# Converting weight loads on GpSimd, and a new order of front, convolution and end, in a hybrid attention and convolution layer

## The chip, the cores and the metric

The kernel runs on the 8 cores of one Trainium2 chip. Each core computes half of one sequence: 2048 of the 4096 tokens of one of four batches. The cores exchange nothing while they run. The metric is the time of the slowest core, in microseconds (us) on the device.

## The reference, cut to what matters

One decoder layer with a model width of 1024:

```python
xn = rms_norm(h, g_mix_norm)                       # rows of 1024
q, k, v, u = split(xn @ w_in)                      # 512, 512, 512, 1024 columns
attn = moba_attention(rope(q), rope(k), v)         # 8 heads of 64; own block of 256 and the 3 best past blocks
a, gte = split(u + b_glu); c = a * sigmoid(gte)
c = causal_depthwise_conv(c, w_dw, 31) + b_dw      # 512 channels, 31 taps
conv = swish(layer_norm(c, g_conv_ln, b_conv_ln))
h = h + concat([attn, conv]) @ w_out
hn = rms_norm(h, g_mlp_norm)
h = h + square(relu(hn @ w_mlp_in)) @ w_mlp_out    # 4096 hidden columns
return rms_norm(h, g_final)
```

## The kernel before

All engines follow one list, `slots`. Slot after slot, each engine's program goes through the same items and does those that are its own, so the place of an item in the list is its place in the queue of its engine; semaphores carry what has to wait. The engines are TensorE (PE), VectorE (DVE), ScalarE (ACT), GpSimd (POOL) and SyncE (SP), which issues nearly all loads and stores. One big SBUF tensor, `BIG`, holds nearly everything, so it stands on both sides of most rows of the profile.

**Front.** The first slot (line 401 on) is a list written out by hand: tiles of x are loaded (`ldx`), squared and scaled (`sq`, `sc`), transposed on PE (`tr`), and w_in is loaded and converted (`ldw`, `cw`). Projection jobs (`jp`, `job`; PE lines 657 and 662) then make V, K, Q and the two halves of the gated unit (`g` and `a`). For each of 16 pieces of the gated unit DVE transposes the piece into `hTt` (L1184), GpSimd rearranges it into `hTp` (`hp`, L1371), and SP writes it to the scratch memory `h_scratch` (`hw`, L1499). `hTt` is a single buffer, so the next transposition waits for GpSimd; `hTp` has two, so GpSimd waits for the write of two pieces before.

**Attention.** 288 units follow, one slot each, in four chunks of 512 tokens, eight heads each. A unit is two score matmuls (L601), one exponential on ACT (L870) and two matmuls with V (L624). Into the slots of the first three chunks the projection of the next chunk is spread. The last chunk has 120 units, 15 a head, and begins at slot `E0`.

**Convolution.** `at(k, ...)` puts items behind unit k of the last chunk. SP loads the taps in eight pieces (`wt`), GpSimd converts each to bf16 (`wb`, L1395), DVE copies them into the diagonal blocks `BD` (`bd`, L1050), which were zeroed first (`bz`, L1041), and rearranges the rows (`hc`, L1059 and L1064). PE does the convolution of 16 units in three pieces each (`cp`, `cp`, `cv`, L698 and L699) in slots 14 to 54; DVE adds the bias (L1080), forms the sums for the LayerNorm (`s1` L1086, `sqy`, `s2` L1090), PE sums over the channels (`mom`, `lnx`), GpSimd takes a power (`lnr`, L1399), DVE normalises (`ls`, `ln`, L1114 to L1129), ACT takes tanh (`th`, L849) and DVE multiplies (`co`, L1136). The loads of w_out (`wol`) are staged by SP and converted by GpSimd (`woc`, L1405), while GpSimd also does the last multiplication of the attention (`fin`, L1384).

**Output projection.** 16 tiles of 128 tokens, 16 matmuls each (L742), DVE adds the row of x (L1252), ACT squares with a sum (L900), GpSimd forms the inverse root (L1426, L1428), DVE scales the row to `hn` (L1259), and a transposing DMA that ACT issues (L907) writes it into the columns that the MLP reads. The weight of this norm, `g_mlp`, is not applied here: it multiplies the rows of w_mlp_in when they are converted.

**MLP.** 32 items, eight blocks `fb` of 512 hidden columns times four groups `tc` of 512 tokens. An item is 32 matmuls up (L759) and 32 down (L778), with relu on ACT (L915), the square on DVE (L1267) and the sum on DVE (L1319). The weights of the next block come as four SP loads of 1 MB of f32 into two stages (`stage`), and ACT and DVE convert half each (`cast_act`, L888 and L891; `cast_dve`, L1243 and L1246) between the items.

**End.** In the last block each tile's sum of squares (`a_ssq`, L947) and inverse root follow its last addition, DVE scales the row with `gfin` (`finish`, L1271), and SP stores it (L1630, the last tile in halves L1634). In item 30 DVE calls `finish(i - 2)` ahead of `up_dve(31, [ti])` and of the addition. ACT does the relu of item 31 for one group behind each sum of squares.

## Time and profile before

| | |
|---|---|
| three runs | 1081.38, 1082.54 (the median), 1094.81 us |
| the profiled execution | 1082.24 us |
| its span, slowest core (core 7) | 1080.7 us |
| the other cores | 1073.8 to 1080.3 us |
| busy: PE, DVE, ACT, POOL | 1011.0 (94%), 619.9 (57%), 522.3 (48%), 151.5 us (14%) |

Busy is the time in which an engine works on an instruction; a wait for a semaphore is not busy. All rows below are of core 7. In a row of a timeline the time in brackets is how long the engine stood idle before the instruction, and behind the arrow stands the engine, or the DMA, that ended that wait. An x and a number is a count of instructions; a time in front of a count is that of all of them together. SPq and ACTq rows are the issuing of DMAs, from the queues of SP and ACT.

### The profile page before, as it was taken

How to read it: one execution, taken by the hardware profiler on the slowest of the kernel's cores; microseconds unless marked ns; L12 is line 12 of the kernel's file. 1: busy time of each engine (PE TensorE's matmuls, PEld its weight loads, DVE VectorE, ACT ScalarE, POOL GpSimd, SP SyncE). 2: the span in 40 equal slices, each digit the busy share in tenths (PEclk: the TensorE clock that was granted, in tenths of full speed). 3: DMA queues.
4: the chain of work that ended last, by engine and by line, in shares of the span. 5: the costliest groups of instructions: out<-in, count | busy, mean ns of one | idle time of the engine just before them, and what ended most of it. 6: DMA issues, size and time to landing. Idle time of an engine off the chain costs nothing.

```text
span 1080.7 us, 17738 instructions; the slowest of 8 cores (1073.8 to 1080.7 us)
## 1 busy us (share of the span) xinstructions
PE 1011.0 (94%) x5362; PEld 475.4 (44%) x5362; DVE 619.9 (57%) x982; ACT 522.3 (48%) x697; POOL 151.5 (14%) x222
## 2 busy tenths in 40 slices
PE   3987989999999999899889999999999999999995
PEld 2443444454444454454334444444444444444442
DVE  2674446426432233699945656565656565656587
ACT  4643346566766768788983432222222222222143
POOL 2122014103210030401531200000000000000023
PEclk9998999999999999999999999999999999999999
DMA  8987344315422212634487943131313131312034
GB/s 265 315 222 217 99 118 106 117 61 142 112 73 74 51 46 59 209 101 119 115 275 163 222 89 114 38 117 40 117 40 117 39 118 39 117 40 79 1 131 181
DMA packets 71403, 126.95 MB, mean 117 GB/s; under 512 B 24048, under 2 KB 36976, under 8 KB 70768
## 3 DMA queue, kind: packets, MB, share of 16 engines
q1 hardware_dynamic: 54128, 121.57, 36.6%
q10 hardware_dynamic: 17184, 4.25, 2.8%
...
## 4 chain that ended last, share of the span: by engine, by line
PE 75%; DMA 7%; DVE 6%; issue 5%; ACT 3%; POOL 1%; SPq 1%; ACTq 0%; DVEq 0%; POOLq 0%
PE ps_JB L759 19%; PE ps_SA L778 19%; PE ps_SA L601 9%; PE ps_JB L662 9%; PE ps_OB L624 7%; PE ps_JB L657 4%; DMA sb_BIG<-sb_BIG 2%; ACT sb_BIG L870 2%; DMA sb_BIG<-x_loc 2%; PE ps_SA L742 2%; PE ps_JB L624 1%; PE ps_TB L635 1%; DVE sb_BIG L1319 1%; PE ps_SA L657 1%; PE ps_SA L662 1%
## 5 line engine op out<-in xcount | busy, mean ns | idle before, releaser
L870 ACT ACTIVATE sb_BIG<-ps_SA 128x1024 bf16<-128x1024 f32 (+1 forms) x288 | 278.3, 998 | 67.5 <-PE ps_SA L601 49.8
L778 PE MATMUL ps_SA<-sb_BIG 128*128 128x512 bf16 x1024 | 227.6, 379 | 3.6 <-DVE sb_BIG L1319 1.8
L759 PE MATMUL ps_JB<-sb_BIG 128*128 128x512 bf16 x1024 | 226.9, 379 | 1.2 <-ACT sb_BIG L915 1.2
L915 ACT ACTIVATE sb_BIG<-ps_JB 128x512 f32<-128x512 f32 x128 | 76.1, 596 | 300.3 <-PE ps_JB L759 296.8
L601 PE MATMUL ps_SA<-sb_BIG 80*128 80x512 bf16 (+3 forms) x640 | 176.8, 357 | 12.3 <-ACT sb_BIG L870 10.0
L1319 DVE TENSOR_TENSOR sb_BIG<-ps_SA,sb_BIG 128x1024 f32<-128x1024 f32 x128 | 156.5, 1224 | 53.3 <-PE ps_SA L778 53.0
L759 PEld LDWEIGHTS ps_JB<-sb_BIG 128*128 128x128 bf16 x1024 | 100.0, 98 | 122.5 <-issue 2.1
L1267 DVE TENSOR_TENSOR sb_BIG<-sb_BIG 128x512 bf16<-128x512 f32 x128 | 88.4, 692 | 114.2 <-ACT sb_BIG L915 114.0
L778 PEld LDWEIGHTS ps_SA<-sb_BIG 128*128 128x128 bf16 x1024 | 96.8, 98 | 128.9 <-issue 23.4
L662 PE MATMUL ps_JB<-sb_BIG 128*128 128x512 bf16 x544 | 135.3, 382 | 6.4 <-DVE sb_BIG L1180 3.4
L624 PE MATMUL ps_OB<-sb_BIG 128*128 128x512 bf16 (+3 forms) x512 | 133.2, 350 | 3.5 <-DVE sb_BIG L1219 3.2
L601 PEld LDWEIGHTS ps_SA<-sb_BIG 80*128 80x128 bf16 x640 | 56.2, 98 | 84.8 <-issue 50.2
L662 PEld LDWEIGHTS ps_JB<-sb_BIG 128*128 128x128 bf16 x544 | 51.8, 97 | 66.8 <-issue 10.9
L1426 POOL TENSOR_SCALAR sb_st<-sb_st 128x1 f32<-128x1 f32 x32 | 9.4, 293 | 483.7 <-ACT sb_BIG L947 427.6
L624 PEld LDWEIGHTS ps_OB<-sb_BIG 128*128 128x128 bf16 x512 | 46.8, 98 | 48.6 <-issue 9.6
L742 PE MATMUL ps_SA<-sb_BIG 128*128 128x512 bf16 x256 | 55.6, 379 | 0.6 <-DVE sb_BIG L1252 0.6
L657 PE MATMUL ps_JB<-sb_BIG 128*128 128x512 bf16 x208 | 53.9, 391 | 1.8 <-DVE sb_BIG L979 1.8
L1219 DVE COPY sb_BIG<-ps_OB 128x512 f32<-128x512 f32 x28 | 19.3, 690 | 53.6 <-PE ps_OB L624 53.6
L1349 POOL TENSOR_SCALAR sb_st<-sb_st 128x1 f32<-128x1 f32 x34 | 8.2, 242 | 273.1 <-ACT sb_BIG L811 272.0
L811 ACT ACTIVATE sb_BIG<-sb_BIG 128x1024 bf16<-128x1024 f32 x34 | 35.8, 1053 | 16.1 <-DMA sb_BIG<-x_loc 15.6
L1384 POOL TENSOR_TENSOR sb_BIG<-sb_BIG 64x512 bf16<-64x512 f32 x28 | 39.3, 1405 | 29.4 <-DMA sb_BIG<-r_scratch 22.3
L963 DVE TENSOR_SCALAR sb_BIG<-sb_BIG,sb_st 128x1024 bf16<-128x1024 f32 x34 | 28.4, 836 | 18.9 <-POOL sb_st L1351 18.9
...
## 6 DMA issues: line engine op xcount, KB each, us to landing
sb_BIG<-w_m SPq DMA_DIRECT2D x32, 1024.0 KB, 5.3
...
sb_BIG<-w_in SPq DMA_DIRECT2D x10, 1024.0 KB, 13.7
...
```

What stands on the lines that cost most here:

```text
L601: ins = pe.matmul(SA[wi % 2][:, col:col + w], lhsT=KA[0:80, n % 2, kt * 128:(kt + 1) * 128], rhs=QP[0:80, c % 2, h, q0:q0 + w], start=True ...
L624: ins = pe.matmul(ob[:, q0:q0 + w], lhsT=VF[:, v0:v0 + 128], rhs=PTb[:, wi % 3, col:col + w], start=(g == 0 and pi == 0), stop=(g == nu - ...
L657: ins = pe.matmul(b, lhsT=xnT[:, p % 2, k, 128 * idx:128 * (idx + 1)], rhs=WIN[:, k, 1024:1536], start=(k == 0), stop=(k == 7))
L662: ins = pe.matmul(b, lhsT=WIN[:, k, w0:w0 + 128], rhs=xnT[:, p % 2, k, :], start=(k == 0), stop=(k == 7))
L742: ins = pe.matmul(SA[i % 2][:, half * 512:(half + 1) * 512], lhsT=MIX[:, k, 128 * i:128 * (i + 1)], rhs=WO[:, k, half * 512:(half + 1) * 5 ...
L759: ins = pe.matmul(JB[ft % 2][:], lhsT=W1B[fb % 2][:, k, ft * 128:(ft + 1) * 128], rhs=HN[:, k, 512 * tc:512 * (tc + 1)], start=(k == 0), s ...
L778: ins = pe.matmul(SA[ti % 2][:, half * 512:(half + 1) * 512], lhsT=FF[:, ii % 2, ft, 128 * ti:128 * (ti + 1)], rhs=W2B[:, fb % 2, ft, half ...
L870: a_exp.on(act.activation(out=PTb[:, wi % 3, 0:w], in_=SA[wi % 2][:, 0:w], func=AF.Exp, scale=0.125))
L915: a_rl.on(act.activation(out=rl[:, ft % 2, :], in_=JB[ft % 2][:], func=AF.Relu))
L1267: v_ff.on(dve.tensor_tensor(out=FF[:, ii % 2, ft, :], in0=rl[:, ft % 2, :], in1=rl[:, ft % 2, :], op=ALU.mult))
L1319: v_acc.on(dve.tensor_tensor(out=H1[i], in0=SA[ti % 2][:], in1=H1[i], op=ALU.add))
L1384: p_fin.on(pool.tensor_tensor(out=MX[r0:r0 + 64, h // 2, 512 * c:512 * (c + 1)], in0=un[r0:r0 + 64, un_slot(n), :], in1=rbc[r0:r0 + 64, q ...
```

## The change

- **Front.** Of the writes of `hTp`, the first four (`hw` 0 to 3) are issued by ACT, and `hw` 0, 1 and 3 stand elsewhere in the list. `hTt` has two buffers. The two small tensors `biasb` and `biasT` share one place.
- **Taps.** DMAs of GpSimd that convert f32 to bf16 load the taps into six buffers, from slot E0-6 on; `wb` is gone. `bz`, the first `bd` and the first `hc` stand before E0.
- **Convolution.** The pieces are spread over slots 2 to 60; the LayerNorm's sums, `mom` (now in two parts), `lnm` to `ln` move. `th` for the first two channel groups stand at slots 89 to 99; for the last two, four halves of `th` and `co` stand behind the last unit. `co` goes in halves.
- **w_out and the first block of w_mlp_in.** Converting DMAs of GpSimd (`wol`, `w1k`) in slots 66 to 108; `woc` is gone. Loads of x for the addition (`h1`) move.
- **Norm's weight.** A table `gmlp` (128x1024 f32) is loaded, and the row is scaled by the inverse root and by it in one instruction in `scale_hn`.
- **Output projection.** Tiles 0 and 1 do their attention half of the sum first, then wait for six halves of `co`; tile 8 waits for all eight.
- **MLP.** No casts on ACT or DVE. Twelve converting DMAs of GpSimd a block (8 pieces of w_mlp_in of 128x512, 4 of w_mlp_out of 128x1024), issued from the loop that forms the inverse roots: the second half of block 0 ahead of `no == 10`, the other blocks ahead of `no == 16`.
- **End.** `finish` leaves item 30's front; relu runs one group ahead on ACT; tiles 10 and 12 are multiplied by `gfin` on GpSimd and scaled on ACT; tile 11 is finished in halves, tile 15 added and squared in halves.

The core of the diff:

```diff
-            ... job_half(0, 1, "a", 1), ("bt", 0), ("sc", 11), ("hw", 0), job_half(1, 1, "a", 1), ("hp", 1),
+            ... job_half(0, 1, "a", 1), ("bt", 0), ("sc", 11), job_half(1, 1, "a", 1), ("hp", 1),
...
+        def write_h(eng, n):
+            c, ct = divmod(n, 4)
+            eng.wait_ge(p_hp.h, n + 1)
+            d_ht[n % 2].on(eng.dma_start(out=h_s[ct, :, c], in_=hTp[:, n % 2, :]), 16)
+                elif kind == "hw" and item[1] < 4:
+                    write_h(act, item[1])
...
-                    if n >= 1:
-                        dve.wait_ge(p_hp.h, n)
-                    v_hT.on(dve.transpose(out=hTt, in_=hTb))
+                    if n >= 2:
+                        dve.wait_ge(p_hp.h, n - 1)
+                    v_hT.on(dve.transpose(out=hTt[:, n % 2, :], in_=hTb))
...
+        def cs(u, k):
+            return 2 + (3 * u + k) * 58 // 48
-            s_ = [14 + (3 * u + k) * 40 // 48 for k in range(3)]
...
+        for ct, half in CO[4:]:
+            at(120, ("th", ct, half))
+        for ct, half in CO[4:]:
+            at(120, ("co", ct, half))
...
+                    d_wt[WTB[k]].on(pool.dma_start(out=wtb[WTB[k]], in_=wtap_d[k // 2, :, 1024 * (k % 2):1024 * (k % 2) + 1024]), 16)
+                elif kind == "w1k":
+                    pool.wait_ge(v_bd.h, 8)
+                    d_w1[0].on(pool.dma_start(out=W1B[0][:, k, :], in_=w1_v[:, k, 0:512]), 16)
+                elif kind == "wol":
                     pool.wait_ge(t_cv.h, 16)
+                    d_wo.on(pool.dma_start(out=WO[:, k, :], in_=w_out_v[:, k, :]), 16)
...
-            outproj(0)
-            outproj(1)
+            outproj(0, range(4))
+            outproj(1, range(4))
+            pe.wait_ge(v_cv.h, 6)
+            outproj(0, range(4, 8))
+            outproj(1, range(4, 8))
...
-                v_hn.on(dve.tensor_scalar(out=hn[:, i % 3, :], in0=H1[i], scalar1=rs, scalar2=None, op0=ALU.mult))
+                v_hn.on(dve.scalar_tensor_tensor(out=hn[:, i % 3, :], in0=H1[i], scalar=rs, in1=gmlp, op0=ALU.mult, op1=ALU.mult))
...
+            def load_w1(fb):
+                if fb >= 2:
+                    pool.wait_ge(t_up.h, 16 * (fb - 1))
+                for k in range(8):
+                    d_w1[fb % 2].on(pool.dma_start(out=W1B[fb % 2][:, k, :], in_=w1_v[:, k, 512 * fb:512 * (fb + 1)]), 16)
+            def load_w2(fb):
+                if fb >= 2:
+                    pool.wait_ge(t_dn.h, 16 * (fb - 1))
+                for f_ in range(4):
+                    d_w2[fb % 2].on(pool.dma_start(out=W2B[:, fb % 2, f_, :], in_=w2_v[:, 4 * fb + f_, :]), 16)
             for no in range(32):
+                if no == 10:
+                    pool.wait_ge(t_pv.h, NU)
+                    load_w2(0)
+                if no == 16:
+                    for fb in range(1, 8):
+                        load_w1(fb)
+                        load_w2(fb)
...
+                if no in (26, 28):
+                    p_gm.on(pool.tensor_tensor(out=H1[no - 16], in0=H1[no - 16], in1=gfin, op=ALU.mult))
...
+            def scale_out(i):
+                act.wait_ge(p_gm.h, (i - 8) // 2)
+                act.wait_ge(p_rs3.h, 17 + i)
+                a_out.on(act.activation(out=H1[i], in_=H1[i], func=AF.Copy, scale=st4[:, 2, i % 4:i % 4 + 1]))
```

## Rows read from the trace of the kernel before

**Rows 1.** Windows by stage: stretch, length, busy PE, PEld, DVE, ACT, POOL, granted clock, DMA share, GB/s.
```profile
82.00:115.00 33.00, 26.85 (x153) 13.51 (x152) 15.20 (x35) 12.46 (x18) 5.42 (x12) 0.90 0.71 221
...
425.00:566.00 141.00, 125.78 (x805) 57.23 (x806) 111.76 (x111) 121.03 (x126) 41.15 (x25) 0.96 0.55 164
566.00:630.00 64.00, 62.81 (x290) 28.00 (x288) 38.02 (x46) 24.80 (x42) 13.96 (x32) 1.00 0.86 189
630.00:1017.00 387.00, 386.74 (x1791) 172.28 (x1792) 233.40 (x267) 97.78 (x155) 0.00 (x0) 1.00 0.22 73
1017.00:1081.00 64.00, 49.75 (x227) 21.43 (x225) 47.58 (x47) 24.89 (x44) 17.87 (x32) 0.96 0.33 132
```
**Rows 2.** Timeline of PE, end of the front: start, time, instruction, count, idle before.
```profile
92.45 3.49 PE L662 MATMUL ps_JB<-sb_BIG 128*128 128x512 bf16 x8 [3.01 <-DVE sb_BIG L1151]
...
96.94 1.89 PE L662 MATMUL ps_JB<-sb_BIG 128*128 128x512 bf16 x8
...
105.63 0.74 PE L635 MATMUL ps_TB<-sb_ident,sb_BIG 128*128 128x128 bf16 x8 [2.27 <-DVE sb_BIG L963]
```
**Rows 3.** Timelines of SP's queue, POOL, DVE and ACT in the same stretch.
```profile
82.30 9.63 SPq L1499 DMA_DIRECT2D h_scratch<-sb_BIG  x4
...
88.19 1.18 POOL L1371 COPY sb_BIG<-sb_BIG 128x256 bf16<-128x256 bf16 x2 [9.14 <-DMA h_scratch<-sb_BIG]
...
89.47 0.71 DVE L1184 STREAM_TRANSPOSE sb_BIG<-sb_BIG 128x512 bf16<-128x512 bf16 x1 [5.41 <-POOL sb_BIG L1371]
...
102.20 1.06 ACT L811 ACTIVATE sb_BIG<-sb_BIG 128x1024 bf16<-128x1024 f32 x1 [2.77 <-DMA sb_BIG<-x_loc]
```
**Rows 4.** Timeline of ACT, two stretches of exponentials of the last chunk.
```profile
426.31 11.50 ACT L870 ACTIVATE sb_BIG<-ps_SA 128x1024 bf16<-128x1024 f32 x12 [0.68 <-PE ps_SA L601]
...
440.81 5.04 ACT L870 ACTIVATE sb_BIG<-ps_SA 128x1024 bf16<-128x1024 f32 x5 [1.12 <-PE ps_SA L601]
```
**Rows 5.** Groups by line, 425 to 566.5 us: busy, mean ns of one, idle before.
```profile
L698 PE MATMUL ps_TB<-sb_BIG 128*128 128x64 bf16 x64 | 7.5, 198 | 3.4 <-DVE sb_BIG L1080 3.4
L698 PE MATMUL ps_JB<-sb_BIG 128*128 128x64 bf16 x64 | 6.4, 197 | 4.0 <-DVE sb_BIG L1080 3.3 <-DVE sb_BIG L1064 0.6
...
L849 ACT ACTIVATE sb_BIG<-sb_BIG 128x1024 f32<-128x1024 f32 x8 | 8.4, 1055 | 0.0
```
**Rows 6.** Timelines around a wait of the convolution: PE's score matmuls behind it, DVE's copies.
```profile
454.20 1.06 PE L601 MATMUL ps_SA<-sb_BIG 80*128 80x512 bf16 x2
...
447.59 4.88 DVE L1050 COPY sb_BIG<-sb_BIG 32x1024 bf16<-32x1024 bf16 x4 [2.98 <-POOL sb_BIG L1395]
...
462.25 1.71 DVE L1050 COPY sb_BIG<-sb_BIG 32x1024 bf16<-32x1024 bf16 x4
```
**Rows 7.** Output projection: POOL's timeline, and DVE's groups by line from 566 to 630 us.
```profile
586.79 0.19 POOL L1426 TENSOR_SCALAR sb_st<-sb_st 128x1 f32<-128x1 f32 x1 [2.74 <-ACT sb_BIG L900]
...
L1259 DVE TENSOR_SCALAR sb_BIG<-sb_BIG,sb_st 128x1024 bf16<-128x1024 f32 x16 | 12.0, 748 | 9.2 <-DMA sb_BIG<-sb_BIG 6.9 <-POOL sb_st L1428 2.3
```
**Rows 8.** Issuing of DMAs: SP's shortest, ACT's transposing one, and the weight loads' landing.
```profile
80.89 0.32 SPq L1494 DMA_DIRECT2D sb_BIG<-b_scratch  x1
...
578.55 1.30 ACTq L907 DMA_TRANSPOSE sb_BIG<-sb_BIG  x1
...
sb_BIG<-w_m SPq DMA_DIRECT2D x32, 1024.0 KB, 5.3
```
**Rows 9.** The end: timelines of PE and DVE, and POOL's multiplications by line.
```profile
1061.12 0.81 PE L778 MATMUL ps_SA<-sb_BIG 128*128 128x512 bf16 x3 [0.86 <-DVE sb_BIG L1319]
1063.72 4.75 PE L778 MATMUL ps_SA<-sb_BIG 128*128 128x512 bf16 x21 [1.79 <-DVE sb_BIG L1267]
...
1072.07 2.47 DVE L1271 SCALAR_TENSOR_TENSOR sb_BIG<-sb_BIG,sb_st 128x1024 f32<-128x1024 f32 x2
...
1076.84 1.41 DVE L1271 SCALAR_TENSOR_TENSOR sb_BIG<-sb_BIG,sb_st 128x512 f32<-128x512 f32 x2 [0.51 <-POOL sb_st L1428]
...
L1384 POOL TENSOR_TENSOR sb_BIG<-sb_BIG 64x512 bf16<-64x512 f32 x28 | 39.3, 1405 | 29.4 <-DMA sb_BIG<-r_scratch 22.3 <-POOL sb_BIG L1384 3.9 <-POOL sb_BIG L1371 2.3
```

More of the change, by code:

```diff
@@ L496, in build_program @@
[L496 to L501 removed]
+                at((78, 85, 101, 107)[ct] + (2 * n if ct < 3 else 3 * n), ("ln", ct, n))
+        for ct in range(2):
+            at((89, 96)[ct], ("th", ct, 0))
+            at((92, 99)[ct], ("th", ct, 1))
+            at((91, 98)[ct], ("co", ct, 0))
+            at((94, 101)[ct], ("co", ct, 1))
+            at((95, 102)[ct], ("h1", 2 * ct + 2), ("h1", 2 * ct + 3))
@@ L704, in piece @@
                     wait_reads(pe, free_by[item])
-                    for a, sig in ((0, v_s1), (1, v_s2)):
-                        for ct in range(4):
-                            pe.wait_ge(sig.h, ct + 1)
-                            ins = pe.matmul(JB[0][:, 64 * a:64 * a + 64], lhsT=qsum, rhs=lnst[:, a, ct, :], start=(ct == 0), stop=(ct == 3))
+                    a = item[1]
+                    sig = (v_s1, v_s2)[a]
+                    for ct in range(4):
+                        pe.wait_ge(sig.h, ct + 1)
+                        ins = pe.matmul(JB[0][:, 64 * a:64 * a + 64], lhsT=qsum, rhs=lnst[:, a, ct, :], start=(ct == 0), stop=(ct == 3))
                     t_mom.on(ins)
@@ L929, in _ @@
                     up_act(0, [2, 3])
-                if i in (3, 6, 9, 12):
-                    next(ld)
             for ii in range(32):
                 fb, tc = ITEMS[ii]
-                if tc == 0 and fb + 1 < 8:
-                    ld = cast_act(fb + 1)
                 if ii + 1 < 31:
@@ L946, in _ @@
                         act.wait_ge(a_ssq.h, no)
-                        a_ssq.on(act.activation(out=junk, in_=H1[i], func=AF.Square, accum_out=st4[:, 0, no % 4:no % 4 + 1]))
-                else:
-                    for _ in range((1, 2, 1, 0)[tc]):
-                        next(ld)
+                        if i < 15:
+                            a_ssq.on(act.activation(out=junk, in_=H1[i], func=AF.Square, accum_out=st4[:, 0, no % 4:no % 4 + 1]))
+                        else:
+                            a_ssq.on(act.activation(out=junk[:, 0:512], in_=H1[i][:, 0:512], func=AF.Square, accum_out=st4[:, 0, 3:4]))
+                            act.wait_ge(v_acc.h, 129)
+                            a_ssq.on(act.activation(out=junk[:, 512:1024], in_=H1[i][:, 512:1024], func=AF.Square, accum_out=st4[:, 1, 3:4]))
+                        if i in (12, 15):
+                            scale_out({12: 10, 15: 12}[i])
         @block.vector
@@ L1309, in _ @@
                     if ii == 30:
-                        finish(i - 2)
                         up_dve(31, [ti])
@@ L1318, in _ @@
                         dve.wait_ge(v_acc.h, u - 15)
-                    v_acc.on(dve.tensor_tensor(out=H1[i], in0=SA[ti % 2][:], in1=H1[i], op=ALU.add))
-                    if fb == 7 and i >= 2 and ii != 30 and i < 14:
+                    if i < 15 or fb < 7:
+                        v_acc.on(dve.tensor_tensor(out=H1[i], in0=SA[ti % 2][:], in1=H1[i], op=ALU.add))
+                    else:
+                        for half in range(2):
+                            cols = slice(512 * half, 512 * half + 512)
+                            dve.wait_ge(t_dn.h, 128 + half)
+                            v_acc.on(dve.tensor_tensor(out=H1[i][:, cols], in0=SA[1][:, cols], in1=H1[i][:, cols], op=ALU.add))
+                    if fb == 7 and 2 <= i < 12:
                         finish(i - 2)
-                if fb < 7:
-                    for _ in range((1, 2, 1, 0)[tc]):
-                        next(ld)
-            for i in range(12, 15):
+                    if fb == 7 and i in (12, 13):
+                        finish(11, slice(512 * (i - 12), 512 * (i - 12) + 512))
+            for i in range(13, 15):
                 finish(i)
```

287 lines of the change are left out of this document (111 added, 176 removed).

## The prediction

> **What bounds the kernel now.** I read the windows by stage first [rows 1]. In the MLP, 630 to 1017 us, PE is busy 386.74 of 387.00 us at full clock: nothing taken from ACT or DVE there can shorten it, only starving it can change it. In the output projection, 566 to 630, PE is busy 62.81 of 64.00. So time can be won in three places. The end of the front, 82 to 115, has 26.85 of 33.00 us busy at a granted clock of 0.90. The last chunk, 425 to 566, has PE busy 125.78 of 141.00 at 0.96, ACT 121.03 and DVE 111.76: three engines near their limit and none at it. The last 64 us have PE 49.75 and DVE 47.58. Then the timelines of these three.
>
> In the front the chain is plain. SP's queue stands 9.63 us over four writes to the scratch; GpSimd waits 9.14 us for such a write, DVE's transposition 5.41 us for GpSimd, and PE 3.01 us for what DVE does behind it [rows 2, 3]. After it eight matmuls cost 3.49 us where the next eight cost 1.89: PE came back at the lower of its two clock levels (1.2 of 2.4 GHz). SP's loads of x stand behind the writes, so ACT waits 2.77 us for a tile, and PE 2.27.
>
> In the last chunk the pace of a clean stretch is ACT's: twelve exponentials in 11.50 us, 0.958 each; with convolution between, five in 5.04, 1.008 each [rows 4]. PE waits 3.4 and 4.0 us ahead of convolution matmuls, nearly all for DVE [rows 5], and after such a wait two score matmuls take 1.06 us [rows 6], where two at full clock, eight in 1.89 [rows 2], should take some 0.5 to 0.6.
>
> **The front.** `hTt` double and the writes on ACT remove the wait of DVE for GpSimd: 3.01 us and 1.60 us of half-speed matmuls (3.49 - 1.89) [rows 2]. The x loads move up by the SP queue's 9.63 us, far more than the 2.77 us they are late [rows 3], which removes the 2.27 us and about 1.1 us of slow matmuls behind it (an estimate from the same ratio of 1.85 over some 2.4 us of work). Together 8.0. ACT gets four issues and waits for GpSimd ahead of each; behind them in its queue stand the projection's evacuations and exponentials, for which PE would wait. ACT is busy 12.46 of 33.00 us [rows 1], so this is covered; were the cover gone, four transposition-like issues at 1.30 us [rows 8] would cost 5.2. I give back 0.5: **-7.5**, bounds -3 and -8.
>
> **The last chunk.** Its 141.0 us split so: 120 exponentials at 0.958, 115.0; 40 slots with convolution at 0.05 more, 2.0; eight tanh in ACT's queue, 8.4 [rows 5]; 15.6 are left, waits and slow-clock matmuls, of which 7.4 are the waits named above. Four of the eight tanh move behind the last exponential: -4.2. Of the 15.6 I let half go, -7.8. The reason is where the waits come from: tap DMA, GpSimd cast, DVE copy, `BD`. Four copies took 4.88 us after a wait of 2.98 for GpSimd's cast, and 1.71 elsewhere [rows 6]. The cast leaves, the first block is built before the chunk starts, and a block now has 7.25 slots instead of 5 (58 or 40 slots for eight). What is late next is DVE: it has 111.76 us of work [rows 1], of which 5.0 leave with half of `co` (four parts at the 1.24 of a finish [rows 9]), in a chunk that shrinks to some 129, and the second `mom` waits for its last reduction. So not all goes. Bounds: none of the 15.6 goes, or all.
>
> Two things cost. The zeroing and the first `hc` now run on DVE before the chunk; if the row loads land late, the last head of the chunk before waits: 1.0. Behind the last exponential PE does 16 half-sum matmuls, 3.46 us at the MLP's 0.216 each (386.74 us for 1791), while one tanh of 1.05 [rows 5] and two half `co`, priced like the 1.24 of a finish [rows 9], need 3.5, with semaphores between: 0.7. The chunk: -4.2 - 7.8 + 1.7 = **-10.3**, bounds -2.5 and -18.
>
> **The output projection.** The scaling of a row turns from 0.748 us [rows 7] into the two-operand form, 2.47 / 2 = 1.24 [rows 9]: 16 x 0.49 = 7.8 us more on DVE, and 5 of `co`, less 3.3 for six casts, an estimate from the casts' nearest price, the scaling's. DVE goes from 38.0 to about 47 of 64 us [rows 1], hidden behind PE's 3.46 a tile; a tile takes DVE 2.5 (an addition priced like a finish, and the scaling). On GpSimd four DMA issues go ahead of the tenth root. No row shows an issue by GpSimd. Nearest below is SP's 0.32, above ACT's transposing 1.30 [rows 8]; I take 1.0, four in 4.0, against 2.74 us that GpSimd idles a tile [rows 7]. 1.3 us late, DVE's slack of 1.0 a tile and PE's second buffer take it up. The eight w_out and eight w_mlp_in DMAs in the chunk lie before 566 us and wait for nothing late. **0**, bounds -1 and +7.
>
> **The MLP.** The casts that go were hidden, 0. The new price is supply: a block needs 4.19 MB in 387 / 7 = 55.3 us, 76 GB/s, and the block's DMAs are let go two blocks ahead, so each has a whole block to land. A 1 MB load of SP lands in 5.3 us, 198 GB/s [rows 8]; taking that, **-0.3** for the odd wait.
>
> **The end.** PE loses 0.86 and 1.79 us for DVE [rows 9] while DVE finishes old tiles first and ACT's relu stands behind a sum of squares. Finishes go behind the additions and relu goes one group ahead: 2.65. Behind the last addition two finishes of 1.24 stand; tile 12's goes to GpSimd and ACT: 1.24. GpSimd's part is 1024 columns where 512 on half the partitions cost 1.40 [rows 9], so 2.8 (down to 1.4), and stands ahead of the roots of tiles 13 to 15; tiles come 1.7 us apart, so the queue has caught up by tile 15, whose root is then the last wait. If not, +2. **-3.9**, bounds -1.5 and -5.
>
> **The sum.** -7.5 - 10.3 + 0 - 0.3 - 3.9 = -22.0. The profiled execution took 1082.24 us (span 1080.7 and 1.5 around it), 0.3 below the median: 1060.2, so **1060 us**. This is almost exactly 2% below 1082.54 (1060.9), and 2% is about what a measurement of this kernel can tell from no change.
>
> **Rivals.**
>
> *The last chunk keeps its waits.* DVE becomes the bound: the later `ln` stands behind the later `mom`, tanh waits for it, and exponentials wait behind tanh. For it speaks that DVE's work there shrinks by only 5 us. Against it, four of eight tanh leave the queue whatever DVE does. Then only 4.2 - 1.7 = 2.5 is won there: 1068.
>
> *GpSimd's issues are slow.* At twice the ACT price, 2.6 us, four of them put the tenth root 10.4 - 2.7 = 7.7 us late, DVE's additions queue behind the scaling, and PE stops some 6.7 us: 1067. A row points that way: DVE's copies and GpSimd slow each other, 4.88 against 1.71 us [rows 6]. The Trainium skill, DMA: Bandwidth & Descriptors, section SWDGE vs HWDGE vs iDMA, says that GpSimd writes the descriptors of its DMAs into SBUF, where a two-port instruction of DVE locks it out, which DMAs from SP and ACT never meet. By that rule the removed SP loads were the safer ones, and the time would be this rival's. Against it, GpSimd has no other work in the projection than 0.74 us a tile.
>
> *Starved MLP, slower.* If converting DMAs bring less than 76 GB/s a core, PE waits at the head of every block for the weights. It decides from 68 GB/s on: then a block takes 61.7 us, seven cost 44 more, and with the 22 won the kernel is 22 slower, 2%. At 60 GB/s it is 1060 + 7 x 14.6 = 1162. For it: no row shows a converting DMA, and its pieces are a quarter and half as large. Against it: SP's loads land at 2.6 times the need. The Trainium skill, DMA: Bandwidth & Descriptors, section Anatomy of one DMA, puts a DMA of GpSimd at 2.0 us and its bytes over 436 GB/s; my estimate from it is 34 us for a block's twelve, one behind another, and then nothing starves.
>
> *More than forecast.* All 15.6 us go in the chunk, and the end gives 5: 1051.
>
> **How the numbers follow.** The forecast (1052 to 1067, its bounds of front, chunk and end taken together) has 0.62, of which 0.38 below 1060.9. More than forecast: 0.12. The chunk keeps its waits: 0.11. Slow issues: 0.09, of both a little below the mark if the front and the end give their most, 0.02. Starved MLP: 0.06. So faster by over 2% is 0.38 + 0.12 + 0.02 = 0.52, slower 0.06, within 2% the remaining 0.42. The range from 1049 to 1070 leaves out the starved MLP and the edges of the other three, under 0.2.
>
> **What would show it.** Front: no wait of PE for L1151's successor and no wait of ACT for x. Chunk: from its first exponential to the first L742 about 131 us, with waits at the convolution under 4 us. Projection: no idle time of PE above 1 us behind additions, the tenth root less than 2 us late. MLP: PE busy within 1 us of its whole window, and no wait for a DMA at a block's head. End: the last matmul 2 to 3 us earlier against the end of the MLP's stretch, and less than 7 us from it to the last store's issue. The prediction is wrong if a wait for weights shows in the MLP, or if the chunk takes over 137 us or under 124.

## The result, and the profile after

The changed kernel takes 1070.86 us (median of six runs, 1068.38 to 1073.88) against 1082.72 before: a ratio of 0.9906, 95% interval 0.9886 to 0.9926. It is faster by about 1%, a little over half of the 22 us forecast, and 0.9 us above the top of the range given. A second number helps to read it. The mean of the eight cores' spans was between 1076.4 and 1077.5 us before (in four sets of runs) and is 1063.8 now, some 13 us less; the slowest core, which sets the time, stands 5.6 us above that mean, and in the profiled execution (1071.9 us, span 1070.3, mean 1063.1) 7.2. There it is core 3. In some runs of the kernels told of here the cores of one die or of both ran longer at a lower granted clock; these runs are left out of every mean and range.

Cut at the same places (the exponentials, the first projection matmul, the relu), the spans are, in us:

| stretch | before, eight cores | core 7 | after, eight cores | core 3 | core 3 - core 7 |
|---|---|---|---|---|---|
| start to first exponential | 83.8 to 86.8 | 86.6 | 84.7 to 86.2 | 86.1 | -0.5 |
| first chunk | 83.3 to 87.7 | 87.7 | 80.5 to 82.4 | 82.0 | -5.7 |
| second and third chunk | 247.2 to 248.4 | 248.4 | 247.2 to 247.5 | 247.4 | -1.0 |
| last chunk | 141.3 to 146.1 | 143.6 | 130.4 to 133.4 | 132.5 | -11.1 |
| projection, to the first relu | 57.2 to 60.9 | 58.0 | 58.1 to 66.8 | 66.8 | +8.8 |
| MLP blocks 0 to 6 | 381.0 to 382.7 | 381.3 | 380.7 to 380.8 | 380.7 | -0.6 |
| last block to the end | 75.1 to 76.6 | 75.1 | 74.9 to 75.3 | 74.9 | -0.2 |

The two cores named are the slowest of the two profiled executions. On them the two stretches that were to give most did so, the projection took 8.8 us back, and the end gave almost nothing. The windows of core 3 after the change (columns as in [rows 1]) show the same:

```profile
82.00:115.00 33.00, 30.12 (x189) 15.75 (x188) 18.58 (x51) 15.30 (x21) 6.17 (x12) 1.00 0.68 217
415.50:548.00 132.50, 122.74 (x817) 57.23 (x816) 101.49 (x111) 120.14 (x125) 31.05 (x30) 0.99 0.50 109
548.00:613.00 65.00, 57.44 (x259) 25.08 (x258) 43.18 (x39) 20.40 (x34) 14.11 (x34) 0.97 0.87 165
613.00:1006.00 393.00, 392.59 (x1819) 174.84 (x1818) 218.63 (x230) 70.18 (x118) 45.33 (x86) 1.00 0.26 40
1006.00:1070.30 64.30, 50.26 (x231) 21.78 (x228) 48.03 (x47) 27.26 (x48) 20.61 (x35) 0.96 0.33 131
```

In the front PE went from 26.85 to 30.12 busy of 33 us and the granted clock from 0.90 to 1.00. The MLP is as full as before. The projection was 62.81 of 64.00 busy and is now 57.44 of 65.00.

**The front** on core 3 (timelines of PE and of ACT's and SP's queues):

```profile
88.73 1.89 PE L674 MATMUL ps_JB<-sb_BIG 128*128 128x512 bf16 x8
91.17 0.61 PE L647 MATMUL ps_TB<-sb_ident,sb_BIG 128*128 128x128 bf16 x8 [0.55 <-DVE sb_BIG L975]
...
99.68 0.61 PE L647 MATMUL ps_TB<-sb_ident,sb_BIG 128*128 128x128 bf16 x8 [0.92 <-DVE sb_BIG L975]
...
83.70 0.33 ACTq L592 DMA_DIRECT2D h_scratch<-sb_BIG  x1
...
83.88 7.40 SPq L1473 DMA_DIRECT2D sb_BIG<-x_loc  x3
```

The eight matmuls that took 3.49 us behind a wait of 3.01 [rows 2] take 1.89 behind none; ACT issues a write in 0.33; SP starts its loads of x at 83.88, where four writes held it until 92 [rows 3]. What is left of the x wait is 0.55 and 0.92.

**The last chunk** on core 3 (groups by line, as in [rows 5]):

```profile
L710 PE MATMUL ps_JB<-sb_BIG 128*128 128x64 bf16 x64 | 7.4, 197 | 2.0 <-DVE sb_BIG L1090 2.0
L710 PE MATMUL ps_TB<-sb_BIG 128*128 128x64 bf16 x64 | 7.3, 196 | 0.9 <-DVE sb_BIG L1090 0.9
...
L1060 DVE COPY sb_BIG<-sb_BIG 32x1024 bf16<-32x1024 bf16 x32 | 16.5, 515 | 0.4
```

The waits ahead of the convolution's matmuls fell from 7.4 to 2.9 us, and DVE's copies no longer wait for GpSimd's cast, 0.4 us in all. What that did for the engine that sets the pace shows in ACT's idle time ahead of its 120 exponentials (before on core 7, after on core 3):

```profile
L870 ACT ACTIVATE sb_BIG<-ps_SA 128x1024 bf16<-128x1024 f32 (+1 forms) x120 | 116.5, 1009 | 20.1 <-PE ps_SA L601 18.4 <-PE ps_SA L604 0.8 <-PE ps_OB L624 0.2
...
L890 ACT ACTIVATE sb_BIG<-ps_SA 128x1024 bf16<-128x1024 f32 (+1 forms) x120 | 116.1, 1007 | 12.5 <-PE ps_SA L613 10.0 <-PE ps_SA L616 1.1 <-PE ps_OB L636 0.3
```

It fell by 7.6 us.

**The projection** on core 3 (timelines of PE, DVE, ACT's queue and GpSimd):

```profile
547.95 31.34 PE L756 MATMUL ps_SA<-sb_BIG 128*128 128x512 bf16 x144
581.31 3.61 PE L756 MATMUL ps_SA<-sb_BIG 128*128 128x512 bf16 x16 [2.02 <-DVE sb_BIG L1250]
586.51 17.43 PE L756 MATMUL ps_SA<-sb_BIG 128*128 128x512 bf16 x80 [1.58 <-DVE sb_BIG L1250]
607.89 5.02 PE L756 MATMUL ps_SA<-sb_BIG 128*128 128x512 bf16 x16 [3.95 <-DVE sb_BIG L1250]
...
572.60 1.28 DVE L1259 SCALAR_TENSOR_TENSOR sb_BIG<-sb_BIG,sb_st 128x1024 bf16<-128x1024 f32 x1 [2.27 <-DMA sb_BIG<-sb_BIG]
...
578.75 1.28 DVE L1259 SCALAR_TENSOR_TENSOR sb_BIG<-sb_BIG,sb_st 128x1024 bf16<-128x1024 f32 x1 [3.73 <-DMA sb_BIG<-sb_BIG]
...
605.33 1.28 DVE L1259 SCALAR_TENSOR_TENSOR sb_BIG<-sb_BIG,sb_st 128x1024 bf16<-128x1024 f32 x1 [6.89 <-DMA sb_BIG<-sb_BIG]
...
570.69 2.91 ACTq L913 DMA_TRANSPOSE sb_BIG<-sb_BIG  x1
...
598.84 6.13 ACTq L913 DMA_TRANSPOSE sb_BIG<-sb_BIG  x1
...
591.16 2.21 POOL L1427 DMA_DIRECT2D sb_BIG<-w_m  x4
```

Read backwards: PE waits for DVE's addition (L1250), because DVE stands in the scaling (L1259) ahead of it and waits there for a DMA from SBUF to SBUF: the transposing DMA that must have read the `hn` buffer of three tiles before. The waits come in two groups. The first lies behind ten loads of x (six from 550 us, four from 564), the second behind the four converting loads of 591. Between the groups a transposing DMA lands as early as 3.1 us after its issue; the one that ends DVE's wait of 6.89 was issued at 591.93 and landed 13.3 us later. GpSimd's issues took 0.55 us each: not the forecast's rival.

It is not that more is moved. The transfers around the projection, 558 to 626 us on core 7 before and 546 to 616 us on core 3 after (a converting load is counted by what it writes):

```profile
DMA packets 17455, 13.65 MB, mean 201 GB/s; under 512 B 14289, under 2 KB 14289, under 8 KB 17449
...
DMA packets 16357, 10.83 MB, mean 155 GB/s; under 512 B 14304, under 2 KB 14304, under 8 KB 16352
```

Four SP loads of 1 MB of weights left this stretch. What is new is that loads come in bursts: six of x issued within 4.1 us, later four converting ones within 2.2.

**The end** on core 3 (timelines of DVE, GpSimd and PE):

```profile
1051.40 3.29 DVE L1271 SCALAR_TENSOR_TENSOR sb_BIG<-sb_BIG,sb_st 128x1024 f32<-128x1024 f32 x1
...
1062.10 1.29 DVE L1271 SCALAR_TENSOR_TENSOR sb_BIG<-sb_BIG,sb_st 128x1024 f32<-128x1024 f32 x1 [1.48 <-POOL sb_st L1454]
...
1051.26 2.36 POOL L1456 TENSOR_TENSOR sb_BIG<-sb_BIG 128x1024 f32<-128x1024 f32 x1
...
1058.66 2.36 POOL L1456 TENSOR_TENSOR sb_BIG<-sb_BIG 128x1024 f32<-128x1024 f32 x1
...
1055.98 3.68 PE L791 MATMUL ps_SA<-sb_BIG 128*128 128x512 bf16 x16 [2.45 <-DVE sb_BIG L1314]
```

One finish on DVE takes 3.29 us where the others take 1.28, in the very time in which GpSimd multiplies, and PE waits 2.45 us for the addition behind it. The same finish takes 3.29 on all eight cores. The second multiplication stands ahead of the roots of tiles 13 to 15, and DVE waits 1.48 for one of them.

### The profile page after: what moved, and what is told of

It reads as the page before. It is cut to its first block, busy times and chain, and to the rows that moved or that the text cites. A ratio compares the mean times of both kernels' runs of the same rounds, so it can differ in the third digit from the quotient of the medians.

```text
span 1070.3 us, 17498 instructions; the slowest of 8 cores (1058.2 to 1070.3 us)
## 1 busy us (share of the span) xinstructions
PE 1003.6 (94%) x5362; PEld 473.5 (44%) x5362; DVE 601.7 (56%) x938; ACT 489.5 (46%) x653; POOL 193.0 (18%) x321
## 4 chain that ended last, share of the span: by engine, by line
PE 81%; DMA 5%; DVE 4%; issue 4%; ACT 3%; POOL 1%; SPq 1%; ACTq 0%; DVEq 0%; POOLq 0%
PE ps_JB L773 20%; PE ps_SA L791 19%; PE ps_SA L613 10%; PE ps_JB L674 10%; PE ps_OB L636 8%; PE ps_JB L669 4%; PE ps_SA L756 3%; ACT sb_BIG L890 2%; DMA sb_BIG<-sb_BIG 2%; PE ps_JB L636 2%; PE ps_SA L674 1%; PE ps_TB L647 1%; DMA sb_BIG<-x_loc 1%; PE ps_SA L669 1%; DMA sb_dn<-sb_BIG 1%
## 5 line engine op out<-in xcount | busy, mean ns | idle before, releaser
L613 PE MATMUL ps_SA<-sb_BIG 80*128 80x512 bf16 (+3 forms) x640 | 174.4, 353 | 9.9 <-ACT sb_BIG L890 6.7
L791 PEld LDWEIGHTS ps_SA<-sb_BIG 128*128 128x128 bf16 x1024 | 96.8, 98 | 127.7 <-issue 21.9
L636 PE MATMUL ps_OB<-sb_BIG 128*128 128x512 bf16 (+3 forms) x512 | 133.5, 351 | 5.3 <-DVE sb_BIG L1231 5.0
L1421 POOL DMA_DIRECT2D sb_BIG<-w_m x56 | 29.7, 564 | 193.3 <-PE ps_JB L773 193.2
L1348 POOL TENSOR_SCALAR sb_st<-sb_st 128x1 f32<-128x1 f32 x34 | 8.2, 242 | 271.3 <-ACT sb_BIG L829 270.8
L1383 POOL TENSOR_TENSOR sb_BIG<-sb_BIG 64x512 bf16<-64x512 f32 x28 | 43.1, 1539 | 20.5 <-DMA sb_BIG<-r_scratch 13.4
L756 PEld LDWEIGHTS ps_SA<-sb_BIG 128*128 128x128 bf16 x256 | 25.0, 99 | 39.8 <-issue 11.8
```

Source lines behind the costliest of these rows:

```text
L613: ins = pe.matmul(SA[wi % 2][:, col:col + w], lhsT=KA[0:80, n % 2, kt * 128:(kt + 1) * 128], rhs=QP[0:80, c % 2, h, q0:q0 + w], start=True ...
L636: ins = pe.matmul(ob[:, q0:q0 + w], lhsT=VF[:, v0:v0 + 128], rhs=PTb[:, wi % 3, col:col + w], start=(g == 0 and pi == 0), stop=(g == nu - ...
L756: ins = pe.matmul(SA[i % 2][:, half * 512:(half + 1) * 512], lhsT=MIX[:, k, 128 * i:128 * (i + 1)], rhs=WO[:, k, half * 512:(half + 1) * 5 ...
L791: ins = pe.matmul(SA[ti % 2][:, half * 512:(half + 1) * 512], lhsT=FF[:, ii % 2, ft, 128 * ti:128 * (ti + 1)], rhs=W2B[:, fb % 2, ft, half ...
L1383: p_fin.on(pool.tensor_tensor(out=MX[r0:r0 + 64, h // 2, 512 * c:512 * (c + 1)], in0=un[r0:r0 + 64, un_slot(n), :], in1=rbc[r0:r0 + 64, q ...
```

## The experiments

All start from the changed kernel. For the projection two theories stood: A, late transposing DMAs and too few buffers; B, DVE's longer scaling. Below, "projection" is the stretch of the table above, first projection matmul to first relu; the expectations of the first four experiments count it to the first MLP matmul, which is 2 us earlier.

**A shorter scaling.**

```diff
-v_hn.on(dve.scalar_tensor_tensor(out=hn[:, i % 3, :], in0=H1[i], scalar=rs, in1=gmlp, op0=ALU.mult, op1=ALU.mult))
+v_hn.on(dve.tensor_scalar(out=hn[:, i % 3, :], in0=H1[i], scalar1=rs, scalar2=None, op0=ALU.mult))
```

> Edit: the scaling of a row is the old one-operand instruction (0.75 us instead of 1.28); the norm's weight is left out. Theory B: DVE has its slack back, PE's waits fall under 1 us on every core, projection 55 to 56.5 us, time about 1062. Theory A: DVE still waits 10 us or more for DMAs on some cores; PE's waits shrink by 1 to 2 us at most, time about 1069.

The kernel leaves the norm's weight out. Measured: ratio 0.9899 (0.9874 to 0.9925), the changed kernel's. Projection 57.3 to 58.0 us on four cores, 63.6 to 66.8 on the other four. Core 7 (group by line, then PE's timeline):

```profile
L1259 DVE TENSOR_SCALAR sb_BIG<-sb_BIG,sb_st 128x1024 bf16<-128x1024 f32 x15 | 11.2, 749 | 19.0 <-DMA sb_BIG<-sb_BIG 16.4 <-POOL sb_st L1454 2.6
```
```profile
584.49 6.52 PE L756 MATMUL ps_SA<-sb_BIG 128*128 128x512 bf16 x16 [4.21 <-DVE sb_BIG L1250]
```

With 0.53 us a tile given back to DVE, it waits 16.4 us for DMAs there, and PE stops in the first group as before. The second group all but goes: 0.27 us of PE on one core, against 0.6 to 4.0 us on seven cores after the change (one profiled execution of each). So theory B falls as the cause of the first group and of the late cores here; in the second group DVE's slack had a part.

**Smaller loads of x.**

```diff
-                d_h1[i].on(sp.dma_start(out=H1[i], in_=x_tiles[i]), 16)
+                w_ = 1024 if i < 6 else 64
+                d_h1[i].on(sp.dma_start(out=H1[i][:, 0:w_], in_=x_tiles[i][:, 0:w_]), 16)
```

> Edit: the loads of x for tiles 6 to 15 bring 64 of 1024 columns, so the rest of these rows is not added. It takes some 19 us of DMA work out of the projection's stretch. Theory A: the first group of waits goes (2.0 + 1.6 us on core 3, 4.2 on core 7) and the second shrinks; projection under 58 us on every core, time about 1063. Theory B: no difference, 1071.

The kernel leaves 960 of 1024 columns of x out of the sum in ten tiles. Measured: ratio 0.9852 (0.9838 to 0.9867), 1066.9 us, the four runs within 2.1 us. Projection 58.0 to 59.3 us on seven cores, 61.4 on core 5. Each core has one wait of PE left, 0.5 to 2.2 us, and all eight lie in the second group; core 5's:

```profile
603.86 5.30 PE L756 MATMUL ps_SA<-sb_BIG 128*128 128x512 bf16 x16 [2.22 <-DVE sb_BIG L1250]
```

The first group is gone with the loads of x. Theory A expected 1063 us, and under 58 us for the projection, which is 60 as counted here: core 5 misses that, and the time is 4 us above. The second group, which was to shrink too, stayed on every core.

**The converting loads of block 0 later.**

```diff
-                if no == 10:
+                if no == 16:
                     pool.wait_ge(t_pv.h, NU)
                     load_w2(0)
```

> Edit: the four converting loads of w_mlp_out's block 0 go from ahead of root 10 to behind root 15. In the changed kernel the output projection (first projection matmul to first MLP matmul) takes 56.1 to 64.8 us on the eight cores, 55.2 to 56.4 before, and PE waits in two groups, around tiles 8 to 10 and around tile 13. Theory A (transposing DMAs share the DMA engines with loads, land late, DVE waits for one of three hn buffers, PE for DVE's addition): the second group, up to 3.95 us a core, goes; the slowest core's projection is about 60 us and the time about 1067. Theory B (the scaling, 0.5 us longer a tile, has used up DVE's slack): no difference, 1071.

Measured: ratio 0.9951 (0.9933 to 0.9968), 1077 us: slower than the changed kernel by 6 (by 5 in the ratios), where both theories said faster or the same. The second group did go: behind 590 us no PE waits in the projection any more, and it takes 57.3 to 58.4 us on six cores, 60.5 and 63.1 on the two where the first group is long. But the first seven MLP blocks take 384.7 to 388.7 us, not 380.7. Core 2 (timelines of ACT, its queue, and PE):

```profile
614.74 7.84 ACTq L913 DMA_TRANSPOSE sb_BIG<-sb_BIG  x1
...
622.74 1.08 ACT L921 ACTIVATE sb_BIG<-ps_JB 128x512 f32<-128x512 f32 x2 [7.56 <-issue]
...
623.48 1.86 PE L773 MATMUL ps_JB<-sb_BIG 128*128 128x512 bf16 x4 [5.04 <-ACT sb_BIG L921]
```

Here is a piece that neither theory had. Sixteen converting loads start right behind the last root, and the last transposing DMA holds ACT for 7.84 us while it is being issued. This is no wait for a semaphore: those come ahead of the issue and are over. The relu behind it in ACT's queue comes late, and PE waits for the relu.

**Eight buffers.**

```diff
-        hn = Carver(off_QP + 8192).get([128, 3, 1024], BF16)
+        hnA = Carver(off_QP + 8192).get([128, 4, 1024], BF16)
+        hnB = sq.bitcast(BF16).rearrange("p (a t) -> p a t", a=4)
+        hn = [hnA[:, a, :] for a in range(4)] + [hnB[:, a, :] for a in range(4)]
...
-                if i >= 3:
-                    dve.wait_ge(d_hT[(i - 3) % 4].h, 16 * ((i - 3) // 4 + 1))
+                if i >= 8:
+                    dve.wait_ge(d_hT[i % 8].h, 16)
...
```

> Edit: eight hn buffers instead of three (the free place of the old weight stages), with a semaphore each, so that neither DVE nor ACT waits for the transposing DMAs of the last seven tiles. Theory A: DVE's waits for DMAs (3.9 to 12.9 us a core) and PE's behind them (0.6 to 7.6) go; projection under 56.5 us on every core, time about 1062, unless the first MLP matmuls then wait for late transpositions. Theory B: DVE's own work is the limit, PE's waits stay, 1071.

ACT's wait ahead of the transposing DMA and PE's ahead of the first block change in the same way. Measured: ratio 0.9863 (0.983 to 0.9897); runs of 1064.4, 1065.5, 1070.9 and 1071.8. In the profiled execution (1064.4) the projection takes 57.3 us on every core, and PE runs through (core 7: DVE's group by line, then PE's timeline):

```profile
L1261 DVE SCALAR_TENSOR_TENSOR sb_BIG<-sb_BIG,sb_st 128x1024 bf16<-128x1024 f32 x15 | 19.2, 1277 | 2.4 <-POOL sb_st L1456 2.4
```
```profile
548.06 55.51 PE L758 MATMUL ps_SA<-sb_BIG 128*128 128x512 bf16 x256
```

DVE's waits for DMAs are gone, 2.4 us for roots are left; that is theory A. But two of the four runs were still 5 to 7 us longer than the other two; no trace shows where.

**Weight loads that wait, with eight buffers.**

```diff
                 if no == 16:
+                    pool.wait_ge(t_up.h, 13)
                     for fb in range(1, 8):
```

> Edit: eight hn buffers and the waiting loads of weight blocks 1 to 7, the end as in the changed kernel. Eight buffers alone gave 1064.4, 1065.5, 1070.9 and 1071.8. Theory A in full (the last transposing DMAs were late behind the first twelve weight loads, and PE's first MLP items behind them): 1063 to 1065, no run above 1067. If the loads do not matter there: the same spread as without the wait, about 1068.

Measured: ratio 0.9848 (0.9808 to 0.9888), runs of 1065.6 to 1071.5. The weight loads of block 1 were not the cause: theory A in full fails here. But its profile caught a late core, core 0, with a projection of 62.9 us against 57.3 on the other seven (timelines of ACT and its queue, DVE and PE):

```profile
574.27 6.11 ACTq L915 DMA_TRANSPOSE sb_BIG<-sb_BIG  x1
...
580.74 5.50 ACTq L915 DMA_TRANSPOSE sb_BIG<-sb_BIG  x1
...
586.45 1.06 ACT L908 ACTIVATE sb_BIG<-sb_BIG 128x1024 bf16<-128x1024 f32 x1 [4.71 <-issue]
...
588.94 1.28 DVE L1261 SCALAR_TENSOR_TENSOR sb_BIG<-sb_BIG,sb_st 128x1024 bf16<-128x1024 f32 x1 [3.51 <-POOL sb_st L1457]
...
591.50 3.61 PE L758 MATMUL ps_SA<-sb_BIG 128*128 128x512 bf16 x16 [2.32 <-DVE sb_BIG L1252]
```

DVE waits for a root now, not for a DMA. Four issues in a row hold ACT, 5.59, 6.11, 5.50 and 3.99 us. The third ends at 586.24; only then can ACT start the next sum of squares, the root follows, and DVE, which needs it, has waited 3.51 us. It is the piece seen above.

**The end, with a multiplication of one column.**

```diff
-p_gm.on(pool.tensor_tensor(out=H1[no - 16], in0=H1[no - 16], in1=gfin, op=ALU.mult))
+p_gm.on(pool.tensor_tensor(out=H1[no - 16][:, 0:1], in0=H1[no - 16][:, 0:1], in1=gfin[:, 0:1], op=ALU.mult))
```

> Edit: GpSimd's two multiplications of a finished row by gfin (tiles 10 and 12) touch one column of 1024, so these two tiles leave that factor out. In the changed kernel the first of them took 2.36 us, beside it one finish on DVE took 3.29 us where others take 1.28, and PE then waited 2.45 us; the second stands on GpSimd ahead of the roots of tiles 13 to 15, for which DVE waits 1.48, 0.51 and 0.85. Theory C (the multiplication holds up DVE and then the roots): the 3.29 falls to 1.28, PE's 2.45 to under 0.6, and from the last block's first matmul to the end of the span the 77.0 us of core 3 become 73 to 74. Theory D (the end is bound by DVE's own list of work): DVE's 3.29 stays, or the stretch shrinks by less than 1.

The kernel leaves the factor `gfin` out of all but one column of two tiles. Measured: the last block to the end 71.9 to 72.3 us on all cores (74.9 to 75.3 after the change; the expectation's 77.0 for core 3 counts from the block's first matmul, two us earlier). Core 3 (timelines of DVE, GpSimd and PE):

```profile
1051.88 1.28 DVE L1271 SCALAR_TENSOR_TENSOR sb_BIG<-sb_BIG,sb_st 128x1024 f32<-128x1024 f32 x1
...
1051.73 0.19 POOL L1456 TENSOR_TENSOR sb_BIG<-sb_BIG 128x1 f32<-128x1 f32 x1
...
1054.44 1.89 PE L791 MATMUL ps_SA<-sb_BIG 128*128 128x512 bf16 x8 [0.44 <-DVE sb_BIG L1314]
```

The same finish takes 1.28, here and on all eight cores, and PE waits 0.44: theory C. The Trainium skill, SBUF — State Buffer, section SBUF: two separate sides, states a rule of this kind: VectorE and GpSimd share a pair of ports, and an instruction of VectorE with two SBUF inputs and one of GpSimd that reads SBUF exclude each other for the whole instruction. The trace agrees: the finish reads the row and `gfin`, and it lost 2.0 us beside a multiplication of 2.36.

**The end, with all finishes on DVE.**

```diff
-                if no in (26, 28):
-                    p_gm.on(...)
...
-                        finish(11, slice(512 * (i - 12), 512 * (i - 12) + 512))
-            for i in range(13, 15):
+                        finish(10, slice(512 * (i - 12), 512 * (i - 12) + 512))
+            for i in range(11, 15):
...
```

> Edit: tiles 10 and 12 are finished on DVE again, tile 10 in two halves behind the additions of tiles 12 and 13, tile 11 and 12 behind the last addition; the rest of the new end stays. Theory C: DVE gets two finishes of 1.28 more but loses the 2.0 of the held one, and its waits for roots (2.8 together) hold most of the rest: the last block to the end of the span 74 to 75 us. Theory D: two finishes more, 79.

Measured: 72.7 to 73.3 us on all cores. In the means, two more finishes on DVE cost 0.8 against the one-column case and are 2.2 better than GpSimd's help.

**Tanh back among the exponentials.**

```diff
-        for ct, half in CO[4:]:
-            at(120, ("th", ct, half))
+        at(108, ("th", 2, 0))
+        at(110, ("th", 2, 1), ("co", 2, 0))
+        ...
+        at(118, ("th", 3, 1), ("co", 3, 0))
```

> Edit: the last four halves of tanh and of the multiplication behind it stand in slots 108 to 119 of the last chunk again, two channel groups as one, and the loads of x for tiles 6 to 9 follow earlier. The last chunk took 131 to 133 us on most cores. The prediction's term: four tanh of 1.05 us back in ACT's queue cost 4.2 us, and the 0.7 behind the last exponential comes back, so the chunk takes 135 to 137. Rival: DVE's later normalisation makes the tanh wait, and exponentials with it, 140 or more. Third: ACT has room, chunk unchanged. The projection: with two or four loads of x less in its first 20 us, theory A expects 1 to 3 us less on the slow cores.

Measured: last chunk 133.5 to 136.9 us, mean 135.7, against 132.0: +3.7 where the prediction's terms make 3.5 (4.2 less 0.7). The projection's worst core is 60.9, not 66.8, and the ratio 0.9874 (0.9853 to 0.9896). That is not slower than the changed kernel, if anything faster, though the mean of the cores is 1.3 us longer: what the four late tanh win in the chunk, the slowest core pays again behind it. The loads of x that were moved with them are the likely reason; they were not moved alone.

**The front undone.**

```diff
-                elif kind == "hw" and item[1] < 4:
-                    write_h(act, item[1])
-                    if n >= 2:
-                        dve.wait_ge(p_hp.h, n - 1)
+                    if n >= 1:
+                        dve.wait_ge(p_hp.h, n)
...
```

> Edit: the front alone goes back: all writes to the scratch on SP at their old places, one transposition buffer. First exponential to the 25th (the first chunk) took 83.3 to 87.7 us before and 80.5 to 82.4 after on the eight cores. If the front's gain is this step, it takes 84 to 88 again, the waits of 9 us on SP's queue and of 3 us on PE come back, and the time is 4 to 6 us longer, 1075 to 1077. Rival: the gain came from elsewhere (the smaller bias tensors, other DMA traffic): 82 or less, 1071.

Measured: first chunk 82.3 to 90.2 us, mean 85.2, against 81.5; the waits are back on core 7 (SP's queue, PE):

```profile
82.73 9.64 SPq L592 DMA_DIRECT2D h_scratch<-sb_BIG  x4
...
92.87 2.56 PE L674 MATMUL ps_JB<-sb_BIG 128*128 128x512 bf16 x8 [2.28 <-DVE sb_BIG L1163]
...
108.07 1.01 PE L647 MATMUL ps_TB<-sb_ident,sb_BIG 128*128 128x128 bf16 x8 [3.97 <-DVE sb_BIG L975]
```

In the runs the gain is smaller than expected: the mean of the cores is 2.6 us longer (1066.4), the slowest core 3.0 on average (five runs of 1071.7 to 1077.4), and the ratio, 0.9903 (0.9884 to 0.9923), can't be told from the changed kernel's. The step does what it was made for, 3.7 us in the mean first chunk; for the metric it is nearer 3 than 6 us, and the ratios do not show it to be more than nothing.

**Every weight load twice.**

```diff
                         load_w2(fb)
+                        for k in range(8):
+                            d_dbl.on(pool.dma_start(out=sqb[:, k, :], in_=w1_v[:, k, 512 * fb:512 * (fb + 1)]), 16)
+                        for f_ in range(4):
+                            d_dbl.on(pool.dma_start(out=thb[:, f_, :], in_=w2_v[:, 4 * fb + f_, :]), 16)
...
```

> Edit: from block 2 on every weight load of the MLP is done twice, the second time into a free place that nobody reads, so GpSimd brings 152 GB/s a core instead of 76. The prediction's slower rival starves the MLP below 76 GB/s. If the supply has twice the need, the MLP's first seven blocks stay within 1 us of 380.7. If it is nearer to its limit, say 100 GB/s, each block from the third on takes 84 us instead of 55 and the time is over 1200.

The doubling starts at block 2. Measured: MLP blocks 0 to 6 in 380.7 to 381.1 us. Core 2 (windows):

```profile
613.00:993.00 380.00, 379.58 (x1759) 168.94 (x1758) 211.83 (x222) 67.80 (x114) 84.08 (x160) 1.00 0.49 75
```

The windows count what is written, 75 GB/s in bf16, so twice that was read. The supply has at least twice the need.

**Three at once.** Eight buffers, the waiting loads, all finishes on DVE; the edits are those above.

> Edit: three at once on the changed kernel: eight hn buffers; tiles 10 and 12 finished on DVE, no multiplication on GpSimd; and the loads of weight blocks 1 to 7 wait until 13 of the first block's 16 groups of up matmuls are done, so that none of them shares the DMA engines with the last transposing DMAs. If theories A and C hold together, the gains add: 57.3 us from the projection's first matmul to the first relu on every core, 73 for the last block, MLP unchanged at 380.7, time 1061 to 1063 and runs within 3 us of each other. If the stragglers of 5 to 7 us on one core that eight buffers left in two of four runs have another cause, they stay: 1064 to 1068.

Measured: ratio 0.9803 (0.9748 to 0.9858), four runs of 1061.4 to 1065.7, three of them above the 1063 that theories A and C gave together. The stretches came as expected: projection 57.3 us on seven cores and 58.3 on one, last block 72.7 to 73.2. In the profiled execution (1065.7) the slowest core, 3, is late elsewhere: its last chunk takes 136.6 us, the others' 131.3 to 134.2; why, no run here shows. Against the kernel with buffers and waiting loads alone the slowest core gains 4.3 us on average and the mean 3.6, of which 2.2 is the end's; the rest is not taken apart.

**Transposing DMAs issued by SP**, on top of these. `turn_hn` leaves ACT's loop and stands in SP's program.

```diff
-                turn_hn(i)
...
+            for i in range(16):
+                if 3 <= i < 7:
+                    sp.wait_ge(v_h1.h, i + 1)
+                    load_h1(i + 9)
+                turn_hn(i)
...
```

> Edit: the kernel with eight hn buffers, finishes on DVE and waiting weight loads, and now SP issues the transposing DMAs instead of ACT, between its last loads of x. With eight buffers one core of one profile still lost 5.6 us in the projection: there ACT was held 5.6, 6.1, 5.5 and 4.0 us while it issued transposing DMAs, its next sum of squares began late, and DVE waited up to 3.51 for the root. Theory E (the issuing engine is held when the DMA engines are full, and what stands behind it in its queue pays): on SP nothing stands behind, every core's stretch from the projection's first matmul to the first relu is 57.3 to 58, and the runs lie within 3 us, 1060 to 1063. Rival: the late transpositions themselves hold up the first MLP matmuls, wherever they are issued: 1063 to 1066 as before.

The last four loads of x and that of `gfin` now stand between the transposing DMAs in one queue, so their times moved too. Measured: 1062.2 us, ratio 0.982 (0.9806 to 0.9834), five runs within 2.6 us (1060.9 to 1063.4), mean of the cores 1058.2. Projection 57.3 us on all eight cores. Core 5 (SP's queue, PE):

```profile
588.38 24.41 SPq L1602 DMA_TRANSPOSE sb_BIG<-sb_BIG  x8
...
549.75 55.51 PE L758 MATMUL ps_SA<-sb_BIG 128*128 128x512 bf16 x256
```

Single issues take as long as they did on ACT, up to 7.53 us (core 4); the eight in the line take 24.41 with the waits between them. In the projection no PE waits behind them, as theory E has it, and the median lies in its range. The first MLP matmuls are not held up, 380.5 to 381.0 us. This kernel takes 1.8% less than before and some 9 us less than the changed one. From the one with three edits at once its ratio can't be told (the intervals overlap); its runs lie closer together, 2.6 us against 4.3.

## Why the prediction was right and wrong

- **Front, -7.5.** The waits went as named, and on core 7's account 6.2 us of the 7.5 are there (start and first chunk). But 87.7 us was the longest first chunk of eight; the mean fell by 3.6, and undoing the step costs the slowest core 3.0 on average. The mechanism held; the term was read from the one core that had it worst, and was at least twice too large for the metric.
- **Last chunk, -10.3.** -11.1 on these two cores, -11.5 in the mean (143.5 to 132.0). Four tanh less 0.7 measured 3.7 for 3.5. Of the 15.6 us of waits 7.8 was to go: ACT's idle time ahead of the exponentials fell by 7.6, and the part that was named, PE's waits ahead of the convolution, from 7.4 to 2.9. Mechanism and size were right.
- **Output projection, 0, bounds -1 and +7.** The step that failed: +8.8 on these two cores, +2.9 in the mean. The prediction priced GpSimd's issues (1.0 us each; 0.55 measured), which were as harmless as it said, and DVE's longer scaling (1.24; 1.28), which was harmless where no transposing DMA was late, as with eight buffers, and not in the second group of waits. What it put at nothing is the transposing DMA beside bursts of other loads: `h1` 6 to 9, moved behind the last exponential, and four converting loads. These DMAs landed up to 13.3 us after their issue, and DVE waited for their buffers. Two signs were there before the change: 6.9 us of DVE idle behind DMAs [rows 7], for which the sum has no term, and ACT's issues of the transposing DMA, shown at 1.30 us in [rows 8] but not always that short (core 7 before: least, median and longest in ns):

```profile
L907 ACTq DMA_TRANSPOSE sb_BIG<-sb_BIG x16: 1231/1269/3228, 578.6 to 629.7; - x16
```

  Its rival with slow GpSimd issues gave 1067, nearer to the measured time than the forecast, by a mechanism that did not occur, which is luck; the rule of the Trainium skill that stood beside it, DMA: Bandwidth & Descriptors, section SWDGE vs HWDGE vs iDMA, had no visible effect here, GpSimd's four issues taking 2.21 us together.
- **MLP, -0.3.** -0.6. The casts were hidden, and the starved rival is far off, as the doubled loads show. The estimate from the Trainium skill, DMA: Bandwidth & Descriptors, section Anatomy of one DMA, was 2.6 and 3.2 us a load; the landings were (DMA issues of the page after: KB each, us to landing)

```profile
sb_BIG<-w_m POOLq DMA_DIRECT2D x64, 128.0 KB, 4.7
sb_BIG<-w_m POOLq DMA_DIRECT2D x32, 256.0 KB, 6.0
```

  longer than the rule, but with a block's 55 us of time.
- **End, -3.9, bounds -1.5 and -5.** The other step that failed, -0.2. Taking the finishes behind the additions and the relu ahead did remove PE's 0.86 and 1.79 [rows 9]. GpSimd's multiplication, priced at 2.8, took 2.36; but it was priced as if it ran beside DVE at no cost, and it holds DVE up for 2.0 of them, which PE pays with 2.45, and then holds up the roots. Without it the end gains 2.2 to 3.0 more, 2.4 to 3.2 in all of the 3.9. The warning was again a row quoted for something else: DVE's copies at 4.88 beside GpSimd and 1.71 alone [rows 6].

Between the two profiled executions the terms add up: forecast -22.0, measured -10.3, a difference of 11.7. The projection holds 8.8 of it, the end 3.7, the front 1.3; the last chunk (0.8), the MLP (0.3) and the two middle chunks (1.0) were better than forecast. That account compares one core with another. In the means of the eight cores the same stretches give: front -3.7 (start and first chunk), middle chunks -0.2, last chunk -11.5, projection +2.9, MLP -1.3, end -0.4, in all -14.2. There the front misses by 3.8 us, the end by 3.5 and the projection by 2.9; the rest of the projection's 8.8 is the late core.

What stays open: why one core and not another is late in a given run. Taking away the loads of x, or the converting loads, takes away its group of waits, so both are shown as causes, and the held issues stand in the traces; what decides which core meets them was not tried. That it is the bursts and not the amount is argued from the transfers, not tried by itself. Why one issue of a transposing DMA is held and the next, beside the same loads, is not, no run shows.
